# Rotary rows exchanged by a VectorE shuffle, and mLSTM score products placed one job earlier

### Which function is being tuned?

```python
def partial_rope(t, positions):            # half = 8
    t1, t2, rest = t[..., :half], t[..., half:ROT_DIM], t[..., ROT_DIM:]
    return concatenate([t1 * cos - t2 * sin, t2 * cos + t1 * sin, rest])

def step(carry, xs):                       # mLSTM, one chunk of 128 tokens
    C, n, m = carry
    ...
    scores = einsum('bhtd,bhsd->bhts', qt, kt) * exp(logw - m_t[..., None])
    num = w_inter * einsum('bhtk,bhvk->bhtv', qt, C) + einsum('bhts,bhsv->bhtv', scores, vt)
    den = w_inter * einsum('bhtk,bhk->bht', qt, n) + sum(scores)
    h = num / maximum(abs(den), exp(-m_t))
    C_new = decay * C + einsum('bhs,bhsv,bhsk->bhvk', ws, vt, kt)
    ...
# then h is normalised over its head, scaled, and multiplied with sigmoid(mo)
```

### What does the change do?

Rotary: the product with the constant matrix is gone from TensorE, with its semaphores and its columns of the constants. VectorE now makes a copy of the rows with partitions 0 to 7 and 8 to 15 of the first 32 exchanged (and in the same way in each group of 32), multiplies it with the sine table, whose sign now carries the minus (the frequency of the first eight rows is negated), and goes on as before. mLSTM: scores and key transposes of head h move from the middle of step 18 + 3h to the middle of step 17 + 3h, where for h > 0 the output transposes of the head before stand; the value products move from the end of step 18 + 3h to its middle; the output transposes write bank 1 instead of 0. ScalarE's exponentials and VectorE's work on the scores (`mem1`) move one step earlier too, on VectorE ahead of `branch`.

```diff
--- before.py
+++ after.py
@@ -52,8 +52,8 @@
 PAR_SINK = PAR_CONV + 12
 NPAR = PAR_SINK + 8
 
-K_ID, K_ONE, K_ROT, K_MASK, K_PREV, K_OWNT, K_PREVT, K_MT, K_FREQ = 0, 128, 256, 384, 512, 640, 768, 896, 1024
-K_HALF_PI = 1025
+K_ID, K_ONE, K_MASK, K_PREV, K_OWNT, K_PREVT, K_MT, K_FREQ = 0, 128, 256, 384, 512, 640, 768, 896
+K_HALF_PI = 897
 K_EPS = K_HALF_PI + 1
 NCONST = K_EPS + 1
 
@@ -263,8 +263,6 @@
         proj = Signal("proj", 29)
         rows_at = Signal("rows_at", 6)
         rows_used = Signal("rows_used", 2 * NB)
-        rot_ps = Signal("rot_ps", 5)
-        rot_used = Signal("rot_used", 5)
         roped = Signal("roped", 5)
         kb_ready = Signal("kb_ready", 1)
 
@@ -706,12 +704,12 @@
                         attn_out(layer, s - 9)
                     if s >= 18 and s < 30:
                         h, r = divmod(s - 18, 3)
-                        if r == 0:
-                            mem1(layer, h)
                         if r == 1:
                             mem3(layer, h)
                         if r == 2:
                             mem4(layer, h)
+                    if 17 <= s < 27 and (s - 17) % 3 == 0:
+                        mem1(layer, (s - 17) // 3)
                     if s == 2:
                         memory_gates(layer, s)
                     if s < 18:
@@ -920,10 +918,14 @@
                             first_part(L, t, n0 + KF + 6)
                 norm_tail(L, n0 + S_FFN - 1)
 
-            def rope(layer, r, t, bank):
-
-                dve.wait_ge(rot_ps.sem, rot_ps.val(layer, r + 1))
-                V.tensor_tensor(ropetmp[:, :], sd[:, bank, :], sinT[:, :], ALU.mult).then_inc(*o.up(rot_used))
+            swap = [*range(8, 16), *range(8), *range(16, 32)]
+
+            def rope(layer, s, t):
+
+                dve.wait_ge(proj.sem, proj.val(layer, proj_count(s)))
+                V.stream_shuffle(ropetmp[:, :], t, swap).then_inc(*o.up())
+                o.settle()
+                V.tensor_tensor(ropetmp[:, :], ropetmp[:, :], sinT[:, :], ALU.mult).then_inc(*o.up())
                 V.tensor_tensor(t, t, cosT[:, :], ALU.mult).then_inc(*o.up())
                 o.settle()
                 V.tensor_tensor(t, t, ropetmp[:, :], ALU.add).then_inc(*o.up(roped))
@@ -1120,7 +1122,7 @@
 
             def mem4(layer, h):
                 dve.wait_ge(m4_ps.sem, m4_ps.val(layer, h + 1))
-                V.scalar_tensor_tensor(out=ytmp[:, :], in0=sd[:, 0, :], scalar=par_all[:, layer, PAR_NW + h:PAR_NW + h + 1],
+                V.scalar_tensor_tensor(out=ytmp[:, :], in0=sd[:, 1, :], scalar=par_all[:, layer, PAR_NW + h:PAR_NW + h + 1],
                                        in1=og[:, h, :], op0=ALU.mult, op1=ALU.mult).then_inc(*o.up(ym_ready))
                 dve.wait_ge(ym_hi.sem, ym_hi.val(layer, h + 1))
                 V.tensor_tensor(yMl[:, h, :], ytmp[:, :], f32(yMh[:, h, :]), ALU.subtract).then_inc(*o.up(ym_lo))
@@ -1175,7 +1177,7 @@
                     if 2 <= s < 7:
                         memory_gates(layer, s)
                     if 18 <= s < 30:
-                        (mem1, mem3, mem4)[r](layer, h)
+                        (mem2, mem3, mem4)[r](layer, h)
 
                     if s == 0:
                         dve.wait_ge(table_ready.sem, 1)
@@ -1185,14 +1187,14 @@
                         rows_out(layer, 2)
                         rows_out(layer, 3)
                     if s == 3:
-                        rope(layer, 0, q[:, 0, :], 0)
-                        rope(layer, 1, q[:, 1, :], 1)
+                        rope(layer, 2, q[:, 0, :])
+                        rope(layer, 2, q[:, 1, :])
                     if s == 4:
-                        rope(layer, 2, q[:, 2, :], 0)
-                        rope(layer, 3, q[:, 3, :], 1)
+                        rope(layer, 3, q[:, 2, :])
+                        rope(layer, 3, q[:, 3, :])
                     if s == 5:
                         rows_out(layer, NB)
-                        rope(layer, 4, kT[:, :], 0)
+                        rope(layer, 4, kT[:, :])
                         for i in range(NB + 1, 2 * NB):
                             rows_out(layer, i)
                     if 7 <= s < 15:
@@ -1211,10 +1213,10 @@
                         projected(layer, s - 1)
                         for c in (2 * (s - 15), 2 * (s - 15) + 1):
                             conv(layer, c)
-                    if s == 17:
-                        projected(layer, s)
-                    if 18 <= s < 30 and r == 0:
-                        mem2(layer, h)
+                    if s == 19:
+                        projected(layer, 17)
+                    if 17 <= s < 27 and (s - 17) % 3 == 0:
+                        mem1(layer, (s - 17) // 3)
                     if 18 <= s < 36 and r == 2:
                         branch(layer, h)
                     if s == 23:
@@ -1405,12 +1407,6 @@
                 to_tokens(3 * layer + 2 * f, n0 + KF, GROUPS_FFN, lambda k: hh[:, k, :], lambda k: hl[:, k, :],
                           lambda k: pe.wait_ge(hid_l.sem, hid_l.val(layer, 22 * f + k + 1)))
 
-            def rotate(layer, r, t, bank, s):
-                pe.wait_ge(proj.sem, proj.val(layer, proj_count(s)))
-                if r >= 2:
-                    pe.wait_ge(rot_used.sem, rot_used.val(layer, r - 1))
-                T.matmul(sd[:, bank, :], const[:, K_ROT:K_ROT + P], t, start=True, stop=True).then_inc(rot_ps.sem, 1)
-
             def middle_job(layer, s):
                 if s == 3:
                     pe.wait_ge(gates_tok.sem, gates_tok.val(layer, 1))
@@ -1422,7 +1418,6 @@
                     T.transpose(sd[0:1, 2, 256:272], rb[:, 127:128], ident[0:16, 0:16])
                     T.transpose(sd[0:1, 2, 272:288], rloc[:, 127:128], ident[0:16, 0:16]).then_inc(ends_ps.sem, 1)
                 if s == 5:
-                    rotate(layer, 4, kT[:, :], 0, 4)
                     pe.wait_ge(carry.sem, carry.val(layer, 1))
                     apart(pe)
                     T.transpose(sd[0:16, 2, 300:301], mrow[0:1, 32:48], ident[0:1, 0:1])
@@ -1436,21 +1431,15 @@
                 if 18 <= s < 30:
                     h, r = divmod(s - 18, 3)
                     if r == 0:
-                        if h == 0:
-                            pe.wait_ge(o_used.sem, o_used.val(layer, 8))
-                            pe.wait_ge(pT_dve.sem, pT_dve.val(layer, 8))
-                            pe.wait_ge(proj.sem, proj.val(layer, proj_count(9)))
-                            pe.wait_ge(rows_used.sem, rows_used.val(layer, 2 * NB))
-                        else:
-
+                        pe.wait_ge(s_ready.sem, s_ready.val(layer, h + 1))
+                        if h:
                             pe.wait_ge(ym_ready.sem, ym_ready.val(layer, h))
                         for n in range(NB):
-                            c = slice(P * n, P * n + P)
-                            T.matmul(sd[:, 0, c], mk[:, h, c], mq[:, h, c], start=True, stop=True)
-                        for n in range(NB):
-                            c = slice(P * n, P * n + P)
-                            ins = T.transpose(sd[:, 2, c], mk[:, h, c], ident)
-                        ins.then_inc(m1_ps.sem, 1)
+                            out_ = sd[:, 1, (P + 1) * n:(P + 1) * n + P + 1] if n < 3 else sd[:, 3, 0:P + 1]
+                            T.matmul(out_, Dm[:, n, :], mvt[:, n, h, :], start=True, stop=True)
+                        for n in range(NB - 1):
+                            ins = T.matmul(sd[:, 2, (P + 1) * n:(P + 1) * n + P + 1], kw[:, n, :], mvt[:, n, h, :], start=True, stop=True)
+                        ins.then_inc(m2_ps.sem, 1)
                     if r == 1:
 
                         pe.wait_ge(st_ready.sem, st_ready.val(layer, h + 1))
@@ -1461,15 +1450,23 @@
                     if r == 2:
                         pe.wait_ge(hn_ready.sem, hn_ready.val(layer, h + 1))
                         for n in range(NB):
-                            ins = T.transpose(sd[:, 0, P * n:P * n + P], numh[:, n, :], ident)
+                            ins = T.transpose(sd[:, 1, P * n:P * n + P], numh[:, n, :], ident)
                         ins.then_inc(m4_ps.sem, 1)
+                if 17 <= s < 27 and (s - 17) % 3 == 0:
+                    h = (s - 17) // 3
+                    if h == 0:
+                        pe.wait_ge(o_used.sem, o_used.val(layer, 8))
+                        pe.wait_ge(pT_dve.sem, pT_dve.val(layer, 8))
+                        pe.wait_ge(proj.sem, proj.val(layer, proj_count(9)))
+                        pe.wait_ge(rows_used.sem, rows_used.val(layer, 2 * NB))
+                    for n in range(NB):
+                        c = slice(P * n, P * n + P)
+                        T.matmul(sd[:, 0, c], mk[:, h, c], mq[:, h, c], start=True, stop=True)
+                    for n in range(NB):
+                        c = slice(P * n, P * n + P)
+                        ins = T.transpose(sd[:, 2, c], mk[:, h, c], ident)
```

(23 more changed lines are left out.)

### What did one profiled run look like?

The page is one execution under the profiler, slowest core; times in us unless marked ns, Lnnn a source line. Parts: engine busy times, 40 slices in busy tenths (PEclk is TensorE's granted clock), DMA queues, the critical chain, the costliest instruction groups (busy, mean ns, idle before and its releaser), DMA issues.

```text
span 2419.4 us, 27051 instructions
## 1 busy us (share of the span) xinstructions
PE 2403.8 (99%) x11532; PEld 2007.9 (83%) x11532; DVE 1047.5 (43%) x1556; ACT 753.5 (31%) x1124; POOL 16.8 (1%) x16
## 2 busy tenths in 40 slices
PE   8999999999999999999999999999999999999998
PEld 7888888878888888888888888888788888888887
DVE  3333236445554643332543332464455547333324
ACT  3232223334443232221232221233344433232311
POOL 0000200000000000000000000000000000000000
PEclk9999999999999999999999999999999999999999
DMA  5323333222233332232232332343232233323231
GB/s 184 105 88 104 109 102 114 90 89 92 92 92 105 122 105 94 98 105 94 98 105 88 104 105 88 101 131 92 70 109 89 84 115 122 105 88 104 87 117 75
DMA packets 209256, 245.60 MB, mean 102 GB/s; under 512 B 10448, under 2 KB 171248, under 8 KB 209136
## 3 DMA queue, kind: packets, MB, share of 16 engines
q1 hardware_dynamic: 209136, 243.87, 30.8%
HBM read 237.53 MB, written 6.31 MB: 101 GB/s over the span
## 4 chain that ended last, share of the span: by engine, by line
PE 99%; DMA 0%; DVE 0%; SPq 0%; issue 0%; DVEq 0%
PE main L1264 22%; PE main L1266 22%; PE main L1265 22%; PE main L1362 5%; PE main L1364 5%; PE main L1363 5%; PE side L1364 4%; PE side L1362 4%; PE side L1363 4%; PE main L1345 1%; PE main L1347 1%; PE main L1346 1%; PE side L1287 1%; PE side L1510 1%; PE side L1484 1%; DMA xt<-x 0%
## 5 line engine op out<-in xcount | busy, mean ns | idle before, releaser
L1264 PE MATMUL main<-xh,wh 128*128 128x512 f32 x2128 | 834.3, 392 | 0.0
L1266 PE MATMUL main<-xl,wh 128*128 128x512 f32 x2128 | 828.5, 389 | 0.0
L1265 PE MATMUL main<-xh,wl 128*128 128x512 f32 x2128 | 828.3, 389 | 0.0
L802 DVE TENSOR_TENSOR wl<-raw,wh 128x1024 fp32r<-128x1024 f32 (+2 forms) x440 | 497.7, 1173 | 732.3 <-ACT wh L542 732.0
L542 ACT ACTIVATE wh<-raw 128x1024 fp32r<-128x1024 f32 (+2 forms) x440 | 424.1, 1014 | 703.9 <-PE main L1266 305.6
L1264 PEld LDWEIGHTS main<-xh,wh 128*128 128x128 f32 x2128 | 399.5, 188 | 86.3 <-issue 4.5
L1266 PEld LDWEIGHTS main<-xl,wh 128*128 128x128 f32 x2128 | 399.4, 188 | 84.2
L1265 PEld LDWEIGHTS main<-xh,wl 128*128 128x128 f32 x2128 | 399.6, 188 | 82.0 <-issue 0.5
L905 DVE SCALAR_TENSOR_TENSOR hp<-main,sil 128x512 f32<-128x512 f32 x88 | 56.7, 686 | 306.3 <-PE main L1266 297.0
L603 ACT ACTIVATE hh<-hp 128x512 fp32r<-128x512 f32 x88 | 54.1, 633 | 353.4 <-DVE hp L905 353.4
L1362 PE MATMUL main<-wh,hh 128*128 128x512 f32 x352 | 137.5, 391 | 0.0
(11 more groups left out here) (226 smaller groups left out, 2160.4 us busy)
## 6 DMA issues: line engine op xcount, KB each, us to landing
raw<-gu SPq DMA_DIRECT2D x176, 512.0 KB, 4.6
raw<-w_in SPq DMA_DIRECT2D x100, 512.0 KB, 4.6
raw<-down SPq DMA_DIRECT2D x80, 512.0 KB, 4.2
raw<-w_branch SPq DMA_DIRECT2D x24, 512.0 KB, 4.0
raw<-w_out SPq DMA_DIRECT2D x16, 512.0 KB, 4.3
raw<-w_in SPq DMA_DIRECT2D x28, 256.0 KB, 3.4
raw<-down SPq DMA_DIRECT2D x16, 256.0 KB, 3.0
spill<-xt SPq DMA_DIRECT2D x8, 512.0 KB, 6.7
```

The costliest lines, as they stand in the source:

```text
L802: ins = V.tensor_tensor(put(wl[slot]), get(raw[slot]), f32(put(wh[slot])), ALU.subtract)
L1264: T.matmul(out, hi, rh(k), start=k == 0, stop=False)
L1265: T.matmul(out, lo, rh(k), start=False, stop=False)
L1266: ins = T.matmul(out, hi, rl(k), start=False, stop=k == kk - 1)
```

### What were the times without the change?

| | |
|---|---|
| median of 3 executions | 2420.94 us (2420.01 to 2421.3) |
| the profiled execution's own time | 2421.2 us |
| its span | 2419.4 us |
| TensorE matmul busy | 2403.8 us (99%), 11532 instructions |
| VectorE busy | 1047.5 us (43%) |
| ScalarE busy | 753.5 us (31%) |
| mean granted TensorE clock | 0.999 |
| chain that ended last | PE 99% |

### Faster or slower?

New time over old: 0.9975, so close to no change.

| | before | changed |
|---|---|---|
| median | 2421.22 us (12 executions) | 2415.10 us (2414.45 to 2416.08, 12 executions) |
| ratio | | 0.9975, 95% interval 0.9967 to 0.9983 |
| span of the profiled execution | 2419.4 us | 2414.3 us |
| TensorE matmul busy | 2403.8 us | 2396.4 us |
| VectorE busy | 1047.5 us | 1054.1 us |

The changed kernel is faster by 6.1 us, which is 0.25%. The forecast was 9.1 us.

The account below looks back on a forecast made before the run. The prediction took TensorE, busy 2403.8 of 2419.4 us, as the bound. About 8.5 us for rotary products and 0.6 to 0.8 for breaks summed to 9.2, less 0.2 for a wait: 2411.8 us, range 2409.5 to 2415.0.

Parts of the forecast that it names:

- What the rotary products cost TensorE: Between slabs on TensorE, two rotary products and their break were put at 1.71 us, so about 8.5 us saved for ten.
- The shuffles are off the path: On VectorE, the shuffles and one more pass per rotary row, about 0.7 us each, were taken to cost no time.
- Eight breaks fewer: In TensorE's mLSTM part, eight fewer interruptions for side products, at about 0.1 us each, were to save 0.6 to 0.8 us.
- The third head's wait: Gated products behind VectorE's score work just fit, but additions in the third head may lose a few tenths; 0.2 us taken off.
- The way to a slower kernel: ScalarE's late table load and exponentials stall TensorE 2.5 us at six seams, 15 us in all, ending near 2427; slower: 0.02.

### Why was the prediction wrong in size and right in direction?

The prediction said 2411.8 us, 9.1 under the 2420.94 us that it had for the kernel before, with a range of 2409.5 to 2415.0; the kernel took 2415.1, 6.1 under the 2421.22 us measured beside it. (The terms of its sum, 9.2 less 0.2, give 9.0.) The main cause of the measured gain is that TensorE, which is busy 99% of the time, no longer makes ten rotary products of 0.86 us each (8.6 us); with this part of the change alone the kernel took 2415.03 us, with the other part alone 2421.55, beside 2421.2 before. The main cause of the missing 3 us is a wait that the same part makes: 1.2 us in each layer, 2.4 us in all.

- **What the rotary products cost TensorE: right.** The prediction read 8.5 us for ten from the distances between the starts of TensorE's products; the trace of the changed kernel has 4.32 us less in each layer, 8.6 in all. The Trainium skill, "FP8 and Floating Point Precision", section "TensorE Precision Notes", puts a true f32 product at four passes through the array; the trace agrees, at 0.86 us for 512 columns, 3.8 times the 0.227 us after which an ordinary product of this kernel, in the reduced form, is followed by the next.
- **"The shuffles are off the path": wrong, and this is the step that failed.** The prediction put what VectorE takes over at nothing. The size of a shuffle was right: 0.73 us where 0.7 was estimated, and it is the only pass added to a rotary row. But VectorE, busy 44% over the whole kernel, had almost no idle time from 418.0 us to 433.7, in the very steps from which the rotary products were taken. In this stretch lie three of the five shuffles, and behind them a value row (mLSTM values that VectorE takes out of a PSUM bank with an addition) whose bank TensorE writes first in step 6. In the kernel before, VectorE had that row out 2.2 us before TensorE came. In the changed one TensorE comes 4.3 us earlier, and the row only 1.1 us earlier: it is out at 434.1, where TensorE could begin at 433.1. TensorE waits, and with the slower start of its first products the loss is 1.2 us. With the row evicted ahead of the passes on kT the wait is gone and the kernel takes 2413.0 us; with the shuffles left out, and the rows not exchanged, it is gone too, at 2412.67, since the row then comes 3.5 us earlier and keeps 1.3 us to spare. Only the three shuffles of steps 4 and 5 matter for this, as VectorE still had idle time just ahead of 418.0. So the cause is the three added passes in a full queue ahead of the row: TensorE's earlier arrival took 0.9 us of the 2.2 and would not have made a wait alone. The trace of the kernel before shows both the row with its 2.2 us and VectorE's full queue ahead of it; the prediction did not ask which of VectorE's results TensorE waits for next.
- **Eight breaks fewer, 0.6 to 0.8 us: wrong in count and size.** A break is a place where TensorE leaves the main products for side products. Each head had four, 16 in a layer; the change has 13, since the first head's scores still stand alone in step 17. Three are saved in a layer, six in all, not eight. The traces show 0.14 us gained for the first two of them, and 0.09 for the third where no wait stands behind it, so 0.45 us in all.
- **The third head's wait: seen, but taken too small.** The prediction let the gated products of steps 20 and 23 just fit, and they did: TensorE has no wait behind either. For step 26, where an addition follows each product, it took 0.2 us off for both layers; the traces of the kernels with and without the wait differ by 0.43 us in the first layer and 0.45 in the second, 0.9 in all. VectorE runs the score work first there, with 0.75 us of waiting for ScalarE's exponentials. With two of the gated products put ahead of that work, the wait was gone from the trace and the kernel took 2411.96 us instead of 2413.0.
- **So the mLSTM part is worth nothing or slightly less:** 0.45 us gained at breaks, 0.9 lost at step 27, 0.45 us later in the trace, and alone 1.0002 times the time before (0.9993 to 1.0011).
- **The way to a slower kernel did not come about.** The prediction held it possible that ScalarE's table load and exponentials stall TensorE by 2.5 us at each of six places. The table load of 1.28 us ran while VectorE was still at the passes ahead of its wait, the exponentials cost VectorE 0.75 us of idle time, and TensorE showed no wait at four of the six places and 0.4 us at the other two.

The sum with the measured terms is -8.6 + 2.4 + 0.4 = -5.8 us. With both waits taken away by order alone, the same change gave 2411.96 us, close to the time that was forecast.

### What carries over to other kernels?

When work moves from the engine that bounds the kernel to one that is 44% busy, look at the second engine's timeline in the steps concerned, not at its share: list the results that the first engine waits for next, and add to each what now stands ahead of it in program order. Subtract from each result's slack both the added work and the time by which the first engine comes earlier, and add the time by which the second engine's own work starts earlier, where it had waited for the first: here 2.2 - 2.35 - 4.3 + 3.5 = -0.95 us, and -1.0 was measured. Without the last term one would expect a wait of more than 4 us. A result that frees a bank belongs ahead of work that nobody waits for soon; here one moved line was worth 2.1 us more, beside the 6.1 us of the whole change.

### What did the runs show of the hardware?

The shuffle within groups of 32 partitions took 0.73 us for 128x512 f32, hardly more than the 0.69 us of a product of two tensors of that size, and loading its mask 0.00 to 0.01 us. The Trainium skill, "VectorE: DVE Perf Modes", section "The perf-mode tier table", puts a shuffle of 2048 elements at about 2400 ns, beside 2293 for an f32 product of two tensors; the trace has a small distance between the two as well, 726 against 692 ns at 512.

```profile
L926 DVE STREAM_SHUFFLE ropetmp<-q 128x512 f32<-128x512 f32 x8 | 5.8, 726 | 0.0
L928 DVE TENSOR_TENSOR ropetmp<-ropetmp,sinT 128x512 f32<-128x512 f32 x10 | 6.9, 692 | 0.3
```

A wait of TensorE cost more than the idle time that stands beside its product: 0.92 us was shown as idle and 1.2 us were lost. The idle time counts from the end of the record before, at 433.28, where the next product could have started at 433.12; and the first pair behind the wait is 0.33 us apart, against 0.23 for products that run on. At step 27 the record before lasts until 699.23, so that of 0.4 us lost only 0.13 are idle, and the wait does not show among the products' waits at all, but only among those of the weight loads.
